# Values and gate of a retention head in one product by tokens, 512 columns wide, in two passes over four joint weight slabs

## The chip, the cores and the metric

The kernel runs on one core of a Trainium2 chip (trn2). The metric is device microseconds of one execution. Engines are called as in the profile: PE is TensorE's matmul, PEld its weight load, DVE is VectorE, ACT is ScalarE, POOL is GpSimd, SP is SyncE.

## The reference

Two layers of a backbone on 512 latent tokens and 128 context tokens (640 in all, five tiles of 128), width 1024. The part that matters here is the retention branch, four heads a layer, each with q and k of width 128 and values and gate of width 256:

```python
rq, rk, rv, rg, nq, nk, nv = project_in(hm, w_in)
y, s_f, s_b = retention_bidir(rq, rk * k_scale, rv, log_g, s0_f, s0_b)
mu = mean(y); var = mean(square(y - mu))            # over a head's 256 values
yn = (y - mu) * rsqrt(var + EPS) * gn_gain
y_ret = silu(rg) * yn
```

The gate's silu, a row's inverse deviation and the gain of a channel are factors of the same element, so they can be multiplied in any order.

## The kernel before

Every float32 product is three: each operand is split into a high part and the rest (`hi`, `lo`), and PE adds hi x hi, hi x lo and lo x hi (`product`, lines 464 to 466). The high part is an ACT copy, the low part a DVE subtraction.

Weights come in slabs of 128 x 1024 (512 KB). SP loads them, in the order of use, into a ring that has four places while the heads run; a load waits until PE is done with the slab that had the place. For each slab ACT writes `wh` (line 1080) and DVE `wl` (line 1499). Both do so at fixed places in their own programs, wherever `split()` stands. An engine works off its program in order, so a split waits for all that is written ahead of it. PE waits for `w_lo` of a slab before the first product that uses it.

A head has six slabs. On PE: the q column and the k column (`column`, output by channels, 48 products of 320 tokens each); `turn_head`, ten transposes that turn the normalised y of the head before from tokens to channels; `values` (two slabs, both waited for at its start; output by tokens, 120 products of 256 columns); then scores of keys and queries (`score`, in the order 4, 0, 1, 2, 3) with a gate column behind the second and another behind the fourth; the state (`st`, into tp); the context tile's output; and the big product of scores and values with the cross terms of the old state, 24 x 3 products of 256 columns into one unit. `unit` stands for two PSUM tiles of two banks each, which PE takes in turn; a taker waits until the other engines have released it.

DVE and ACT work beside it. When the q and k columns end, ACT copies them to SBUF, swaps halves for the rotation, and DVE rotates (lines 1709 to 1712); both split q and k, and the two decayed copies of q (`qdh`, `qdl`). DVE's `head_norm` multiplies the turned y of the head before by gain and gate. At the start of a head DVE also takes the statistics of y (`head_stats`) and scales it (`head_scaled`) after ACT's root (`head_root`); before these it computes two pieces of the modulation (`modulation`, line 1599) from the weights `w_ada`, in heads 1 to 3 of a layer. POOL loads those weights, two places deep, in a queue that reads, per head:

```python
g.wait_ge(s0_ready, h)
g.dma_start(s0r[:, :, :], state_in[h]).then_inc(s0_in, 16)
if h % RH:
    modulation(7 if h % RH == 1 else 5)
g.wait_ge(st_ready, h + 1)
g.dma_start(state_out[h], st[:, :, :]).then_inc(st_saved, 16)
```

`st_ready` is given by ACT's copy of `st` out of PSUM. DVE's first `modulation(2)` of a head stands ahead of `head_stats`.

Of the kernel before, what the change touches and what calls it, by code (L numbers as in the profile page):

```python
# [119 lines left out]
def build(nc, x_in, w_main, w_first, w_ada, params, decay, state_in, ctx_k, ctx_v, biases, ccol, cvec,  # L120
# [3 lines left out]
    with ctx:  # L124
# [78 lines left out]
        sg = r0("sg", [P, 2, T]); st = r0("st", [P, 2, DV]); xf = r0("xf", [P, 2, NS])  # L203
# [133 lines left out]
        unit_hi, const_in, cv_load, const_set, ada_done, cs_ready, mod_ready = sems("unit_hi const_in cv_load const_set ada_done cs_ready mod_ready")  # L337
# [4 lines left out]
        lg_e, lg_z, dst_ready, dexp_ready, swap_ready, roped, qk_hi, qk_ready = sems("lg_e lg_z dst_ready dexp_ready swap_ready roped qk_hi qk_ready")  # L342
        qd_full, qd_hi, qd_ready, s0_in, s0_hi, s0_ready = sems("qd_full qd_hi qd_ready s0_in s0_hi s0_ready")
# [115 lines left out]
        def _(pe):  # L459
# [51 lines left out]

            def turn_tile():
# [78 lines left out]
            for l in range(DEPTH):  # L591
# [12 lines left out]
                for h in range(RH):  # L604
# [39 lines left out]


# [3 lines left out]
                    u = U.take()  # L649
                    pe.wait_ge(s0_ready, heads.count + 1)  # L650
                    pe.wait_ge(qd_ready, heads.count + 1)
                    for t in range(4):
                        out = u[:, t // 2, t % 2 * DV:(t % 2 + 1) * DV]
                        for i in range(4):
                            if t == 0:
                                pe.wait_ge(p_ready, heads.count * 5 + i + 2)
                            at_ = slice(i * NS + t * P, i * NS + (t + 1) * P)
                            product(out, (ph[:, at_], pl[:, at_]), (vh[:, i, :], vl[:, i, :]), i == 0, False)
                        for d in range(2):
                            at_ = slice(t * P, (t + 1) * P)  # L660
                            mm = product(out, (qdh[:, d, at_], qdl[:, d, at_]), (s0h[:, d, :], s0l[:, d, :]), False, d == 1)
                    U.give(mm)
# [407 lines left out]
        def _(act):  # L1070
# [46 lines left out]

            act.wait_ge(cv_load, 16)
# [23 lines left out]
            for l in range(DEPTH):  # L1142
                act.wait_ge(const_in, (l + 1) * CONSTS)
                for h in range(RH):
# [12 lines left out]
                    for n, (to, sw, scale) in enumerate(((qs, qsw, 1.0), (ks, ksw, K_SCALE))):  # L1157
# [9 lines left out]
                        if h and n:  # L1167
                            U.add()
# [17 lines left out]
                    for d in range(2):  # L1186
                        act.activation(kz[:, d, :], tp[0][:, 0:P], ACT.Copy, scale=zh[:, d:d + 1])
# [9 lines left out]
                    def gate_c(c):  # L1197
                        u = U.get()
                        U.release(act.activation(halves(sg[:, c, :]), u[:, :, 0:HALF], ACT.Silu))

                    p_split(0)
                    p_split(1)
                    gate_c(0)
# [3 lines left out]
                    gate_c(1)  # L1207
                    p_split(4)
                    split()
# [279 lines left out]
        def _(dve):  # L1489
# [193 lines left out]
            for l in range(DEPTH):  # L1683
                dve.wait_ge(const_in, (l + 1) * CONSTS)
                for h in range(RH):
# [76 lines left out]
                    if h:  # L1762
                        modulation(1)
# [468 lines left out]
```

## Time and profile before

| | |
|---|---|
| median of 3 runs | 2224.93 us (2220.21 to 2231.70) |
| profiled execution | 2224.93 us, span 2223.2 us |
| mean granted clock of PE | 0.987 |
| instructions in the span | 34106 |
| main weights (raw<-w_main) | 276 DMAs of 512 KB, 4.1 us from issue to landing |

The span is from the first to the last instruction of the profiled execution; its own time, 1.7 us longer, is what compares with the runs. The layers' heads lie from 56 to 285 us and from 1155 to 1385 us of the span. A granted clock of 1.00 is 2.4 GHz and one of 0.50 is 1.2 GHz; a window's value is the mean over it.

### The profile page before, as it was taken

Reading aid. Unit: us, or ns where it says so; the run is one execution under the profiler, and the core shown is the slowest. Engines: PE = TensorE matmul, PEld = TensorE weight load, DVE = VectorE, ACT = ScalarE, POOL = GpSimd, SP = SyncE. Lnnn points to the kernel's source line nnn. Section 1 sums busy time; section 2 is a strip of 40 time slices with the busy share of each in tenths; the row PEclk is TensorE's granted clock in tenths of the full one; section 3 lists DMA queues with packets and bytes.
Section 4 is the critical chain, followed back from the end, with each engine's and each line's share of the span. In section 5 each row is a group of like instructions: output and inputs, shape, how many; then the busy total and the mean of one; then the engine's idle time right before and its main releaser. Section 6 shows DMA issues by size and latency. Waiting matters only on the chain. (4 is left out here: it accounts for less than half of the span.)

```text
span 2223.2 us, 34106 instructions
## 1 busy us (share of the span) xinstructions
PE 2139.6 (96%) x14080; PEld 2029.8 (91%) x14080; DVE 1562.2 (70%) x2451; ACT 927.7 (42%) x1462; POOL 112.7 (5%) x208
## 2 busy tenths in 40 slices
PE   5999999999998999999979999999999989999997
PEld 3999999999978899999869999999999888999996
DVE  5677766477757787887776776755764557787785
ACT  4644432466243433333365454325653433333332
POOL 1000000110000000000000000111100000000000
PEclk9999999999999999999989999999999999999998
DMA  7333244234344222222323332542233411222223
GB/s 278 118 108 111 91 166 141 100 99 149 101 133 158 67 77 87 85 77 95 142 109 114 114 114 82 171 148 78 89 115 70 178 57 58 95 76 81 91 76 133
DMA packets 62955, 246.22 MB, mean 111 GB/s; under 512 B 8080, under 2 KB 8112, under 8 KB 60240
## 3 DMA queue, kind: packets, MB, share of 16 engines
q1 hardware_dynamic: 41040, 153.12, 20.9%
q0 software_dynamic: 21760, 90.91, 11.7%
q8 instruction: 112, 1.84, 0.3%
q14 instruction: 43, 0.35, 0.1%
HBM read 230.34 MB, written 13.66 MB: 110 GB/s over the span
## 5 line engine op out<-in xcount | busy, mean ns | idle before, releaser
L1499 DVE TENSOR_TENSOR wl<-raw,wh 128x1024 fp32r<-128x1024 f32 x204 | 247.1, 1222 | 148.7 <-ACT wh L1080 145.9
L476 PE MATMUL unit<-hmh,wh 128*128 128x320 f32 x1152 | 348.1, 310 | 2.9 <-DVE sig L1978 2.6
L477 PE MATMUL unit<-hml,wh 128*128 128x320 f32 x1152 | 347.4, 309 | 0.0
L1080 ACT ACTIVATE wh<-raw 128x1024 fp32r<-128x1024 f32 x204 | 210.0, 1050 | 128.1 <-DMA raw<-w_main 128.1
L479 PE MATMUL unit<-hmh,wl 128*128 128x320 f32 x1152 | 263.1, 310 | 0.0
L1599 DVE CUSTOM_DVE_ANT_0 junk<-ada,csb,par 128x1024 f32<-128x1024 f32 x160 | 205.6, 1285 | 29.1 <-DMA ada<-w_ada 9.0
L476 PEld LDWEIGHTS unit<-hmh,wh 128*128 128x128 f32 x1152 | 216.9, 188 | 4.1 <-issue 3.4
L477 PEld LDWEIGHTS unit<-hml,wh 128*128 128x128 f32 x1152 | 216.9, 188 | 0.7
L464 PE MATMUL unit<-wh,hmh 128*128 128x256 f32 (+1 forms) x640 | 201.6, 315 | 9.5 <-DVE t L1525 3.6
L466 PE MATMUL unit<-wh,hml 128*128 128x256 f32 (+1 forms) x640 | 199.8, 312 | 0.0
L465 PE MATMUL unit<-wl,hmh 128*128 128x256 f32 (+1 forms) x640 | 199.6, 312 | 0.0
L479 PEld LDWEIGHTS unit<-hmh,wl 128*128 128x128 f32 x1152 | 193.0, 188 | 0.0
L464 PE MATMUL unit<-wh,hidh 128*128 128x512 f32 x440 | 173.8, 395 | 9.1 <-DVE wl L1499 9.1
L465 PE MATMUL unit<-wl,hidh 128*128 128x512 f32 x440 | 172.9, 393 | 0.0
L466 PE MATMUL unit<-wh,hidl 128*128 128x512 f32 x440 | 172.8, 393 | 0.0
L464 PE MATMUL unit<-hmh,wh 128*128 128x320 f32 (+2 forms) x384 | 126.3, 329 | 14.5 <-DVE hml L1509 14.5
L464 PEld LDWEIGHTS unit<-wh,hmh 128*128 128x128 f32 x640 | 123.1, 192 | 18.4 <-DVE t L1525 4.4
L466 PEld LDWEIGHTS unit<-wh,hml 128*128 128x128 f32 x640 | 122.9, 192 | 7.1
L465 PEld LDWEIGHTS unit<-wl,hmh 128*128 128x128 f32 x640 | 123.1, 192 | 6.5
L465 PE MATMUL unit<-hml,wh 128*128 128x320 f32 (+2 forms) x384 | 121.8, 317 | 0.0
L466 PE MATMUL unit<-hmh,wl 128*128 128x320 f32 (+2 forms) x384 | 121.6, 317 | 0.0
L464 PEld LDWEIGHTS unit<-wh,hidh 128*128 128x128 f32 x440 | 83.6, 190 | 26.5 <-issue 9.6
(435 smaller groups left out, 5257.9 us busy)
## 6 DMA issues: line engine op xcount, KB each, us to landing
raw<-w_main SPq DMA_DIRECT2D x276, 512.0 KB, 4.1
ada<-w_ada POOLq DMA_DIRECT2D x80, 512.0 KB, 4.3
first<-w_first SPq DMA_DIRECT2D x8, 1024.0 KB, 19.3
x<-x_keep POOLq DMA_DIRECT2D x3, 2560.0 KB, 9.5
bias<-biases POOLq DMA_DIRECT2D x32, 192.0 KB, 2.7
x<-x POOLq DMA_DIRECT2D x2, 2560.0 KB, 12.4
x_keep<-x POOLq DMA_DIRECT2D x10, 512.0 KB, 2.9
bias<-biases POOLq DMA_DIRECT2D x16, 256.0 KB, 4.1
```

The costliest lines, as they stand in the source:

```text
L464: pe.matmul(out, a[0], b[0], start=first, stop=False)
L465: pe.matmul(out, a[0], b[1], start=False, stop=False)
L466: return pe.matmul(out, a[1], b[0], start=False, stop=last)
L476: pe.matmul(u[:, h, 0:n], a[0], xs[h][0], start=f, stop=False)
L477: pe.matmul(u[:, h, 0:n], a[0], xs[h][1], start=False, stop=False)
L479: mm = pe.matmul(u[:, h, 0:n], a[1], xs[h][0], start=False, stop=z)
L1080: act.activation(wh[slot[i]][:, :], raw[slot[i]][:, :], ACT.Copy).then_inc(w_hi[slot[i]], 1)
L1499: dve.tensor_tensor(wl[slot[i]][:, :], raw[slot[i]][:, :], f32(wh[slot[i]][:, :]), ALU.subtract)\
L1599: a = dve.tensor_tensor_reduce(junk[:, :], ada[ada_slot[i]][:, :], csb[:, which, :], 1.0, par[:, l, B_ADA + chunk:B_ADA + chunk + 1], ALU. ...
```

## The change

The 256 columns of a head's values and the 256 of its gate are joined: four slabs of 256 rows x 512 columns (a, b, c, d below) in place of two of values and two of gate. Pass one takes token tiles 0 and 1 through a, b, c and d; pass two (`late_tiles`) takes tiles 2, 3 and 4 through them, the scores between its parts. Tile 4 goes into `tp[0]`. The gate comes out by tokens, as y does, so DVE multiplies y by it in `head_scaled`, and `head_norm` is left with the gain alone and moves to ACT. The big product moves ahead of state and context tile. POOL's program and SP's are unchanged.

On PE:

```diff
+            def values_and_gate(out, t, n, part):
+                hi, lo = part
+                for k in range(2 * n, 2 * n + 2):
+                    a = [m[:, k, t * P:(t + 1) * P] for m in (hmh, hml)]
+                    mm = product(out, a, (hi[:, k % 2, :], lo[:, k % 2, :]), k == 0, k == KD - 1)
+                return mm
...
                         column()
                         column()
                         turn_head()
-                    values()
+                    parts = []
+                    u = U.take()
+                    for n in range(4):
+                        parts.append(slab(512)[1:])
+                        for t in range(2):
+                            mm = values_and_gate(u[:, t, :], t, n, parts[n])
+                    U.give(mm)
+                    late = U.take()
+                    U.add()
+                    def late_tiles(n):
+                        for t in (2, 3):
+                            mm = values_and_gate(late[:, t - 2, :], t, n, parts[n])
+                        if n == 3:
+                            mm.then_inc(unit_ready, 1)
+                        mm = values_and_gate(tp[0][:, :], 4, n, parts[n])
+                        mm.then_inc(last_psum, 1)
+                        slab_done.append((last_psum, heads.count * 4 + n + 1))
+                    late_tiles(0)
                     pe.wait_ge(qk_ready, heads.count * 2 + 2)
-                    pe.transpose(tp[0][:, 0:P], ks[:, NS:T], ident[:, :]).then_inc(kt_ready, 1)
+                    pe.wait_ge(st_ready, heads.count)
+                    pe.transpose(tp[1][:, 0:P], ks[:, NS:T], ident[:, :]).then_inc(kt_ready, 1)
...
                     score(0)
                     score(1)
-                    column()
+                    late_tiles(1)
                     score(2)
                     score(3)
-                    column()
+                    late_tiles(2)
+                    late_tiles(3)
                     score(4)
+                    u = U.take()
+                    pe.wait_ge(s0_ready, heads.count + 1)
+                    pe.wait_ge(qd_ready, heads.count + 1)
+                    out = [u[:, t // 2, t % 2 * DV:(t % 2 + 1) * DV] for t in range(4)]
+                    for pair in ((0, 2), (1, 3)):
+                        for t in pair:
+                            for d in range(2):
+                                at_ = slice(t * P, (t + 1) * P)
+                                product(out[t], (qdh[:, d, at_], qdl[:, d, at_]), (s0h[:, d, :], s0l[:, d, :]), d == 0, False)
+                        for i in range(4):
+                            pe.wait_ge(p_ready, heads.count * 5 + i + 2)
+                            if i == 2:
+                                pe.wait_ge(unit_free[(U.count - 1) % 2], (U.count - 1) // 2 + 1)
+                            for t in pair:
+                                at_ = slice(i * NS + t * P, i * NS + (t + 1) * P)
+                                mm = product(out[t], (ph[:, at_], pl[:, at_]), (vh[:, i, :], vl[:, i, :]), False, i == 3)
+                    U.give(mm)
                     pe.wait_ge(kz_ready, heads.count + 1)
+                    pe.wait_ge(last_ready, heads.count + 1)
                     for d in range(2):
                         mm = product(tp[1][:, d * DV:(d + 1) * DV], (kzh[:, d, :], kzl[:, d, :]),
                                      (vh[:, 4, :], vl[:, 4, :]), True, True)
                     mm.then_inc(st_psum, 1)
                     u = U.take()
                     pe.wait_ge(p_ready, heads.count * 5 + 1)
                     U.give(product(u[:, 0, 0:DV], (ph[:, 4 * NS:], pl[:, 4 * NS:]), (vh[:, 4, :], vl[:, 4, :]), True, True))
-                    u = U.take()
-                    pe.wait_ge(s0_ready, heads.count + 1)
-                    pe.wait_ge(qd_ready, heads.count + 1)
-                    for t in range(4):
-                        out = u[:, t // 2, t % 2 * DV:(t % 2 + 1) * DV]
-                        for i in range(4):
-                            if t == 0:
-                                pe.wait_ge(p_ready, heads.count * 5 + i + 2)
-                            at_ = slice(i * NS + t * P, i * NS + (t + 1) * P)
-                            product(out, (ph[:, at_], pl[:, at_]), (vh[:, i, :], vl[:, i, :]), i == 0, False)
-                        for d in range(2):
-                            at_ = slice(t * P, (t + 1) * P)
-                            mm = product(out, (qdh[:, d, at_], qdl[:, d, at_]), (s0h[:, d, :], s0l[:, d, :]), False, d == 1)
-                    U.give(mm)
```

On ACT (its waits and the order of the rest as the second pair of orders below shows):

```diff
+            def head_norm(h):
+                u = U.get()
+                l = (heads.count - 1) // RH
+                if h == 0 and l:
+                    act.wait_ge(x_saved, l * (TILES + 1) * 16)
+                gain = [par[:, l, GN + h * 2 + c:GN + h * 2 + c + 1] for c in range(2)]
+                for c in range(2):
+                    a = act.activation(yret[:, h * 2 + c, 0:NS], u[:, c, :], ACT.Copy, scale=gain[c])
+                U.release(a)
+                for c in range(2):
+                    a = act.activation(yret[:, h * 2 + c, NS:T], sc[0][:, c * P:(c + 1) * P], ACT.Copy, scale=gain[c])
+                a.then_inc(yret_ready, 1)
...
-                            U.add()
+                            head_norm(h - 1)
...
                     act.activation(qdh[:, 1, :], ksw[:, :], ACT.Copy).then_inc(qd_hi, 1)
-                    u = U.get()
-                    hi_of_unit(vh[:, 0:4, :].rearrange("p (a b) n -> p a (b n)", a=2), u[:, :, :])
+                    split()
+                    def values_and_gate(ts, view):
+                        act.activation(sg[:, ts, :], view[:, :, DV:], ACT.Silu)
+                        hi_of_unit(vh[:, ts, :], view[:, :, 0:DV])
+                    values_and_gate(slice(0, 2), U.get()[:, :, :])
                     U.add()
-                    u = U.get()
-                    hi_of_unit(vh[:, 4, :], u[:, 0, 0:DV])
-                    U.add()
-                    split()
                     act.wait_ge(s0_in, (heads.count + 1) * 16)
```

On DVE:

```diff
                 for t in range(TILES):
-                    a = dve.tensor_scalar(y[:, t, :], y[:, t, :], y_mv[:, t, 0:1], y_rs[:, t:t + 1], ALU.subtract, ALU.mult)
-                a.then_inc(yn_scaled, 1)
...
+                    dve.tensor_scalar(y[:, t, :], y[:, t, :], y_mv[:, t, 0:1], y_rs[:, t:t + 1], ALU.subtract, ALU.mult)
+                dve.drain()
+                dve.tensor_tensor(y[:, :, :], y[:, :, :], sg[:, :, :], ALU.mult).then_inc(yn_scaled, 1)
...
                         if h and n:
-                            head_norm(h - 1)
+                            U.add()
...
                     lo(qdl[:, 1, :], ksw[:, :], qdh[:, 1, :]).then_inc(qd_ready, 1)
+                    split()
                     wait_hi()
                     u = U.get()
-                    U.release(lo(vl[:, 0:4, :].rearrange("p (a b) n -> p a (b n)", a=2), u[:, :, :],
-                                 vh[:, 0:4, :].rearrange("p (a b) n -> p a (b n)", a=2)))
-                    wait_hi()
-                    u = U.get()
-                    U.release(lo(vl[:, 4, :], u[:, 0, 0:DV], vh[:, 4, :]))
-                    split()
+                    U.release(lo(vl[:, 0:2, :], u[:, :, 0:DV], vh[:, 0:2, :]))
                     dve.wait_ge(s0_hi, heads.count + 1)
                     lo(s0l[:, :, :], s0r[:, :, :], s0h[:, :, :]).then_inc(s0_ready, 1)
...
                     split(2)
                     if h:
                         modulation(1)
+                    wait_hi()
+                    u = U.get()
+                    U.release(lo(vl[:, 2:4, :], u[:, :, 0:DV], vh[:, 2:4, :]))
                     dve.drain()
                     decay_(4)
                     p_lo(4)
+                    wait_hi()
+                    lo(vl[:, 4, :], tp[0][:, 0:DV], vh[:, 4, :]).then_inc(last_ready, 1)
                     split()
-                    U.add(4)
+                    U.add(2)
```

And where the slabs are laid out:

```diff
-        parts += [slabs_of(q[:, a], P), slabs_of(k[:, a], P), slabs_of(v[:, b], 256, 4), slabs_of(g[:, b], P)]
+        parts += [slabs_of(q[:, a], P), slabs_of(k[:, a], P), slabs_of(np.concatenate([v[:, b], g[:, b]], 1), 512, 2)]
```

`split()` takes the next slab in order, and the sixth slab of a head (d; before, the second gate slab) falls to the split that stands near the decayed copies of q. On DVE this is how it stands in head 2 of layer 0, where `wl_52` is that slab's low half, `qdl` the low parts of the decayed q, `vl` those of the values, and `s0l` of the old state. Before:

```order
L1509 TENSOR_TENSOR qdl<-qsw,qdh 128x512
L1509 TENSOR_TENSOR qdl<-ksw,qdh 128x512
L1509 TENSOR_TENSOR vl<-unit,vh 128x1024
L1509 TENSOR_TENSOR vl<-unit,vh 128x256
L1499 TENSOR_TENSOR wl_52<-raw_56,wh_60 128x1024
L1509 TENSOR_TENSOR s0l<-s0r,s0h 128x512
```

And now:

```order
L1554 TENSOR_TENSOR qdl<-qsw,qdh 128x512
L1554 TENSOR_TENSOR qdl<-ksw,qdh 128x512
L1544 TENSOR_TENSOR wl_52<-raw_56,wh_60 128x1024
L1554 TENSOR_TENSOR vl<-unit,vh 128x512
L1554 TENSOR_TENSOR s0l<-s0r,s0h 128x512
L1765 TENSOR_TENSOR pst<-sc,dst 128x128
```

The slab's low half is one place behind the last `qdl` instead of three; it is still behind all of the work on q and k.

On ACT this is the end of head 1 of layer 0 and the start of head 2: `ph` are the high parts of the scores, `wh` of a slab, `y<-unit` 128x1024 is the copy of the big product, `y<-unit` 128x256 that of the context tile, and `st` the state for which POOL waits. Before:

```order
L1199 ACTIVATE sg<-unit 128x640
L1195 ACTIVATE ph<-pst 128x512
L1080 ACTIVATE wh_59<-raw_55 128x1024
L1212 ACTIVATE st<-tp 128x512
L1214 ACTIVATE y<-unit 128x256
L1219 ACTIVATE y<-unit 128x1024
L1148 ACT_TABLE_LOAD
```

And now:

```order
L1243 ACTIVATE ph<-pst 128x512
L1225 ACTIVATE sg<-tp 128x256
L1116 ACTIVATE vh<-tp 128x256
L1112 ACTIVATE wh_59<-raw_55 128x1024
L1260 ACTIVATE y<-unit 128x1024
L1263 ACTIVATE st<-tp 128x512
L1265 ACTIVATE y<-unit 128x256
```

The copy of `st` stood ahead of the big product's and now stands behind it. The values and gate of the late tiles (`sg`, `vh`) are between the scores' high parts.

## Rows read from the trace of the kernel before

**Rows 1.** The page: busy time, share of the span and instructions of each engine.

```profile
PE 2139.6 (96%) x14080; PEld 2029.8 (91%) x14080; DVE 1562.2 (70%) x2451; ACT 927.7 (42%) x1462; POOL 112.7 (5%) x208
```

**Rows 2.** Busy time of the engines, granted clock, DMA, over the four heads of layer 0.

```profile
56.00:300.00 244.00, 243.32 (x1786) 240.19 (x1785) 175.16 (x297) 119.58 (x175) 15.44 (x28) 1.00 0.34 112
```

**Rows 3.** Order of time, PE: start, duration; products 256, 320 and 512 columns wide.

```profile
59.19 0.28 PE L466 MATMUL unit<-wh,hml 128*128 128x256 f32 x1
...
73.22 0.29 PE L466 MATMUL unit<-wh,hml 128*128 128x256 f32 x1
...
74.49 0.32 PE L476 MATMUL unit<-hmh,wh 128*128 128x320 f32 x1
...
80.66 0.31 PE L476 MATMUL unit<-hmh,wh 128*128 128x320 f32 x1
...
748.22 0.40 PE L464 MATMUL unit<-wh,hidh 128*128 128x512 f32 x1
...
752.30 0.39 PE L464 MATMUL unit<-wh,hidh 128*128 128x512 f32 x1
```

**Rows 4.** Order of time, PE: end of the k column of head 2, and the turn.

```profile
157.50 0.31 PE L476 MATMUL unit<-hmh,wh 128*128 128x320 f32 x1
...
171.58 1.03 PE L600 MATMUL unit<-ident,y 128*128 128x128 f32 x8
```

**Rows 5.** Order of time, DVE: head 2, from the last modulation to the q decays.

```profile
173.46 1.23 DVE L1499 TENSOR_TENSOR wl<-raw,wh 128x1024 fp32r<-128x1024 f32 x1 [0.79 <-ACT wh L1080]
174.60 1.40 DVE L1648 SCALAR_TENSOR_TENSOR yret<-unit,par,sg 128x512 f32<-128x512 f32 x2
...
176.44 0.68 DVE L1709 TENSOR_TENSOR ks<-ks,rope 128x512 f32<-128x512 f32 x1
...
177.80 0.69 DVE L1712 TENSOR_TENSOR ks<-ks,ksw 128x512 f32<-128x512 f32 x1
...
183.15 0.68 DVE L1509 TENSOR_TENSOR qdl<-ksw,qdh 128x512 fp32r<-128x512 f32 x1
```

**Rows 6.** Order of time, ACT: the same stretch of head 2.

```profile
174.15 0.63 ACT L1166 ACTIVATE ksw<-ks 64x512 f32<-64x512 f32 x1
...
181.90 0.61 ACT L1174 ACTIVATE qdh<-ksw 128x512 fp32r<-128x512 f32 x1
```

**Rows 7.** Order of time, PE and DVE: head 0 of layers 0 and 1.

```profile
58.88 0.35 PE L464 MATMUL unit<-wh,hmh 128*128 128x256 f32 x1 [0.53 <-ACT qs L1160]
...
70.23 0.69 DVE L1509 TENSOR_TENSOR qdl<-ksw,qdh 128x512 fp32r<-128x512 f32 x1
...
1157.30 0.55 PE L464 MATMUL unit<-wh,hmh 128*128 128x256 f32 x1 [3.35 <-DVE wl L1499]
...
1169.56 0.69 DVE L1509 TENSOR_TENSOR qdl<-ksw,qdh 128x512 fp32r<-128x512 f32 x1
```

**Rows 8.** Order of time, ACT, POOL and DVE: end of head 0, start of head 1.

```profile
93.05 0.58 ACT L1212 ACTIVATE st<-tp 128x512 f32<-128x512 f32 x1
...
93.92 0.55 POOL L1001 DMA_DIRECT2D state_out<-st  x1 [41.84 <-ACT st L1212]
...
99.58 1.28 DVE L1599 CUSTOM_DVE_ANT_0 junk<-ada,csb,par 128x1024 f32<-128x1024 f32 x1 [3.14 <-DMA ada<-w_ada]
...
100.83 1.03 ACT L1219 ACTIVATE y<-unit 128x1024 f32<-128x1024 f32 x1 [5.12 <-PE unit L466]
...
107.31 0.30 ACT L1116 ACTIVATE y_sd<-y_mv,epsc 128x5 f32<-128x5 f32 x1 [0.18 <-DVE y_mv L1630]
```

**Rows 9.** PE after waits: order of time; then windows, PEclk being the granted clock.

```profile
701.89 0.39 PE L476 MATMUL unit<-hmh,wh 128*128 128x320 f32 x1 [2.59 <-DVE sig L1978]
...
1113.87 1.09 PE L522 MATMUL tp<-ident,xs 128*128 128x128 f32 x8 [2.33 <-DVE xs L1539]
...
701.90:707.90 6.00, 6.00 (x30) 6.00 (x31) 4.57 (x5) 3.21 (x4) 0.00 (x0) 0.72 0.00 0
1113.90:1119.90 6.00, 6.00 (x31) 5.04 (x31) 3.72 (x4) 4.86 (x13) 0.00 (x0) 1.00 0.00 1
```

More of the change, by code:

```diff
@@ L1186, in _ @@
                     for d in range(2):
-                        act.activation(kz[:, d, :], tp[0][:, 0:P], ACT.Copy, scale=zh[:, d:d + 1])
+                        act.activation(kz[:, d, :], tp[1][:, 0:P], ACT.Copy, scale=zh[:, d:d + 1])
                     act.drain()
@@ L1206, in _ @@
                     split(2)
-                    gate_c(1)
+                    values_and_gate(slice(2, 4), U.get()[:, :, :])
+                    U.add()
                     p_split(4)
+                    act.wait_ge(last_psum, (heads.count + 1) * 4)
+                    values_and_gate(slice(4, 5), tp[0][:, :].unsqueeze(1))
                     split()
+                    if h == 0:
+                        act.wait_ge(csb_in, (l + 1) * 16)
+                        act.activation(csb[:, :, :], csb[:, :, :], ACT.Silu).then_inc(cs_ready, 1)
+                    u = U.get()
+                    U.release(act.activation(y[:, 0:4, :], u[:, :, :].rearrange("p a (b n) -> p (a b) n", b=2), ACT.Copy))
                     act.wait_ge(st_psum, heads.count + 1)
@@ L1214, in _ @@
                     U.release(act.activation(y[:, 4, :], u[:, 0, 0:DV], ACT.Copy))
-                    if h == 0:
-                        act.wait_ge(csb_in, (l + 1) * 16)
-                        act.activation(csb[:, :, :], csb[:, :, :], ACT.Silu).then_inc(cs_ready, 1)
-                    u = U.get()
-                    U.release(act.activation(y[:, 0:4, :], u[:, :, :].rearrange("p a (b n) -> p (a b) n", b=2), ACT.Copy))
                     heads.add()
@@ L1232, in _ @@
                         if j == 0 and c == 1:
-                            U.add()
-                        if j == 0 and c == 1:
+                            head_norm(RH - 1)
                             act.wait_ge(yret_ready, heads.count - 1)
@@ L1637, in head_scaled @@
                 for t in range(TILES):
-                    a = dve.tensor_scalar(y[:, t, :], y[:, t, :], y_mv[:, t, 0:1], y_rs[:, t:t + 1], ALU.subtract, ALU.mult)
-                a.then_inc(yn_scaled, 1)
-            def head_norm(h):
-                u = U.get()
-                if h == 0 and layer.count:
-                    dve.wait_ge(x_saved, layer.count * (TILES + 1) * 16)
-                gain = [par[:, layer.count, GN + h * 2 + c:GN + h * 2 + c + 1] for c in range(2)]
-                for c in range(2):
-                    a = dve.scalar_tensor_tensor(out=yret[:, h * 2 + c, 0:NS], in0=u[:, c, :], scalar=gain[c],
-                                                 in1=sg[:, c, 0:NS], op0=ALU.mult, op1=ALU.mult)
-                U.release(a)
-                for c in range(2):
-                    a = dve.scalar_tensor_tensor(out=yret[:, h * 2 + c, NS:T], in0=sc[0][:, c * P:(c + 1) * P], scalar=gain[c],
-                                                 in1=sg[:, c, NS:T], op0=ALU.mult, op1=ALU.mult)
-                a.then_inc(yret_ready, 1)
+                    dve.tensor_scalar(y[:, t, :], y[:, t, :], y_mv[:, t, 0:1], y_rs[:, t:t + 1], ALU.subtract, ALU.mult)
+                dve.drain()
+                dve.tensor_tensor(y[:, :, :], y[:, :, :], sg[:, :, :], ALU.mult).then_inc(yn_scaled, 1)
             for t in range(TILES):
@@ L1706, in _ @@
                         if h and n:
-                            head_norm(h - 1)
+                            U.add()
                         dve.wait_ge(swap_ready, heads.count * 2 + n + 1)
@@ L1763, in _ @@
                         modulation(1)
+                    wait_hi()
+                    u = U.get()
+                    U.release(lo(vl[:, 2:4, :], u[:, :, 0:DV], vh[:, 2:4, :]))
                     dve.drain()
@@ L1784, in _ @@
                         if j == 0 and c == 1:
-                            head_norm(RH - 1)
+                            U.add()
                             dve.wait_ge(st_saved, heads.count * 16)
```

10 lines of the change are left out of this document (3 added, 7 removed).

## Prediction

> **What bounds the kernel now.** I read the page first: PE is busy for 96% of the span and no other engine for more than 70% [rows 1]. The windows of layer 0's four heads sharpen this: PE works 243.32 of 244.00 us, at full clock [rows 2]. In the heads every microsecond taken from PE is won, and every wait put in front of it is lost in full. Then I read PE in order of time for the distance from one product's start to the next. From the 118 products 256 columns wide it is (73.22 - 59.19) / 117 = 0.120 us; from seven groups of six 320 wide (80.66 - 74.49) / 42 = 0.147; from 19 that are 512 wide (752.30 - 748.22) / 18 = 0.227 [rows 3]. At 2.4 GHz the columns alone would be 0.107, 0.133 and 0.213, so each product carries about 13 ns whatever its width. Last I read DVE, ACT and POOL around a head's start, for when each thing that PE will ask for is ready. The profiled execution took 2224.93 us (span 2223.2), which is also the median.
>
> Below, a to d are the four joint slabs, Q is the start of a head's q column, K = Q + 14.08 (157.50 to 171.58) the end of its k column [rows 4], and E the end of the product of scores and values.
>
> **Part 1, PE's work.** Before, values and gate are 120 products x 0.120 + 96 x 0.147 = 28.5 us a head. After, they are 120 x 0.227 = 27.2. That is 1.3 us less in each of 8 heads, 10 us in all. The Trainium skill, TensorE: Matmul & The Clock Gate, section "Wait — 56ns, not 53.3ns?", gives a fixed cost of about 2.5 ns a product. By that the 96 products fewer would save 0.24 us a head; the trace shows 13 ns, and the sum goes by the trace.
>
> **Part 2, the last joint slab is late.** Pass one takes tiles 0 and 1 through all four slabs, 12 products or 2.72 us a slab. Before, two slabs occupied PE for 14.4 us ahead of the first gate slab, and the fourth was not wanted until after two scores and a column. Now d is wanted 8.2 us after pass one begins: at K + 1.04 (the turn) + 0.1 + 8.16 = K + 9.3. On DVE its low half stands behind the low parts of q with its decays, which need the rotated k, the end of a long exchange with ACT.
>
> In head 2 that exchange ran so: low half of c at 173.46, head_norm until 176.44, rotation of k, its last step at 177.80, last decayed low part at 183.15 [rows 5]. From the step at 177.80 to the end of that low part (183.83) are 6.0 us. head_norm leaves DVE, so the rotation can start at 173.46 + 1.15 = 174.6, but not before ACT's swap ends at 174.78 [rows 6]: 174.8, 1.6 us earlier. ACT now does head_norm behind the swap: two of 512 columns and two of 128, about 1.6 us, over by 176.4, and the high part of q until 177.1, just ahead of its use. So decays end at 182.2, d's low half at 182.2 + 1.2 = 183.4. With the hand-over to PE this is 183.6, K + 12.0. Its high half on ACT starts after the row at 181.90, now 180.3, and is no later. The new multiplication of y by the gate (1280 columns, 1.5 us by the slope from 0.69 at 512 to 1.23 at 1024 [rows 5]) costs nothing here: the root before it comes 0.5 us sooner, and DVE idled 0.79 us ahead of c. Without both, d is 0.8 us later.
>
> PE thus waits 2.7 us at d. From there 12 + 72 products are left, 19.0 us. What the clock does after such a wait: after one of 2.59 us the granted clock over the next 6 us was 0.72, that is 1.2 GHz for part of it, which costs 0.28 x 6 = 1.6 us; after one of 2.33 us it stayed at 1.00 [rows 9]. The wait is about 2.6 as the profile counts it, nearest the first row, so I take 1.6; the other end is 0. Values and gate end at K + 12.0 + 19.0 + 1.6 = K + 32.6, where before they ended at K + 1.1 + 28.5 = K + 29.6: **+3.0 us**.
>
> Head 0 has no turn and starts pass one right behind its columns, so it waits longer. Layer 0: the last decayed low part starts at 70.23; d's low half ends 0.61 + 1.23 later, at 72.1, and PE goes on at 72.2, to end at 72.2 + 20.6 = 92.8. Before it was 58.88 + 28.5 = 87.4: **+5.4**. Layer 1: 1169.56 + 1.9 = 1171.5, and 1192.1; before 1157.30 + 28.5, and 1.6 for the clock after that wait of 3.35, 1187.4: **+4.7** [rows 7]. The wait for the second value slab, which both stood ahead of the first product, softens into the later one.
>
> **Part 3, the end of a head.** State and context now follow the big product instead of leading it, 0.72 + 0.36 = 1.08 us of PE. The next q column needs the unit that this product filled. ACT's copy starts 0.2 us after its end and takes 1.03 [rows 8]; with the hand-over PE can go on at E + 1.35. That is **+0.3** in each of 8 head ends, and Q = E + 1.4.
>
> **Part 4, a queue behind the state.** On POOL the loads of w_ada for head 1 stand behind state_out and the next state, and state_out waits for ACT's copy of st. Before, ACT made that copy at 93.05 to 93.63, long before E at 100.63, and DVE's first modulation began at 99.58, having waited 3.14 us for its load: 5.95 us from copy to load [rows 8]. Now the copy comes after that of y, E + 1.15 to E + 1.73, and the load lands at E + 7.7 = Q + 6.3 instead of Q - 1.05. DVE does two modulations, then the statistics; ACT's root waits for these (0.18 us before), and ACT reaches q and k only behind it. All of that moves 7.35 us: the root from Q + 6.7 to Q + 14.0; y is scaled by Q + 16.3 and multiplied by Q + 17.8. The turn wants it at Q + 14.1, so PE waits 3.8 us there, and DVE is behind: low half of b Q + 17.8, rotation of q, one modulation until Q + 24.0, low half of c until Q + 25.2, last rotation step of k Q + 26.5, and 6.0 + 1.2 later d: Q + 33.8. Values and gate end at Q + 33.8 + 20.6 = Q + 54.4; before Q + 15.2 + 28.5 = Q + 43.7: **+10.7** in head 1 of each layer. Heads 2 and 3 have two loads taken ahead by the seven of head 1, and their next one is wanted only behind the rotation of q at Q + 13; it hides there.
>
> The rest is covered. Table loads are as many. The big product begins with its cross terms and the keys of tiles 0 and 1, 24 products or 2.9 us for its first pair of outputs, and DVE splits the late tiles' values meanwhile. ACT, with 119.58 of 244 us of work [rows 2], has room for head_norm behind head 3.
>
> **Sum.** Head 0: 5.4 + 4.7. Head 1: 2 x 10.7. Heads 2 and 3: 4 x 3.0. Head ends: 8 x 0.3. Together 45.9, on 2224.93: **2271 us**, 2.1% slower. The saving of part 1 is inside these differences.
>
> **Rivals.**
> The loads are not late (B): had POOL been free of the state, head 1 would cost as heads 2 and 3, 2 x 7.7 less: 2255. For it speaks that contention was heavier around the old copy than it will be around the new one; against, that the row's 3.14 us shows DVE already waiting for just this. Chance 0.12.
> The clock stays up in heads 2 and 3: 4 x 1.6 less, 2265. It is inside the forecast's own range, 2260 to 2279.
> The slab is in time (C), and it ends faster: only part 1 is left with the head ends, 2224.93 - 10.2 + 2.4 = 2217. It needs d's low half 2.7 us sooner in heads 2 and 3 and some 5 sooner in head 0. head_norm's move gives only 1.6, and head 0 has none to move. Chance 0.06.
> The two nearly cancel (S): d waits only in head 0, and the w_ada loads hide: 2224.93 + 10.1 + 2.4 - 6 x 1.3 = 2230. Chance 0.04.
> Width gives little (W): if most of the 13 ns went with the shape of the neighbours and not with the number of products, part 1 would give 2 us instead of 10: 2279. The same 13 ns at three widths are against. Chance 0.03. By the fixed cost in the Trainium skill (TensorE: Matmul & The Clock Gate, the same section) it would be this case.
> A further wait (D): if late tiles' values, the p parts or the b slab also come late by 1 to 2 us a head, 2283 or more. Chance 0.08.
> That leaves 0.67 for the forecast.
>
> **Numbers.** The range reaches from B to the top of the forecast: 2252 to 2282. A change of 0.5%, 11 us, is about what a measurement of this kernel can tell from none. Faster by more 0.05, within it 0.06, slower 0.89.
>
> **What would show it.** Joint products 0.227 us apart. Once a head a wait of PE for the low half of a slab (wl), 2.6 us in heads 2 and 3, some 5 in the others, always with 12 products of pass one to go. A wait of the turn for y in head 1 of both layers only, 3.8 us, with a longer wait of DVE for w_ada ahead of it. A wait of 0.1 to 0.3 for ACT's copy of y at head ends. Granted clock below 1.00 in the heads. I would be wrong if DVE's order let d's low half pass ahead, if loads landed some 5 us sooner after the state's copy, or if a wait I took as covered (score parts, late values) showed up.

## The result, and the profile after

Measured in the same runs, the kernel before took 2224.99 us (median of 4, 2220.21 to 2231.7) and the changed one **2271.05 us** (median of 4, 2267.11 to 2272.32): ratio 1.0196, 95% interval 1.0173 to 1.0219, so it is 2% slower. The prediction was 2271. The profiled execution took 2271.47 us (span 2269.7, against 2223.2).

I read the page first, with the windows of layer 0's four heads behind it. The columns are those of [rows 1] and [rows 2]: in the windows, length, busy us of PE, PEld, DVE, ACT and POOL, granted clock, share of the DMA engines, GB/s.

```profile
PE 2151.0 (95%) x13312; PEld 1995.7 (88%) x13312; DVE 1558.5 (69%) x2435; ACT 939.5 (41%) x1510; POOL 111.7 (5%) x208
```

```profile
56.00:300.00 244.00, 223.92 (x1232) 197.77 (x1231) 164.69 (x280) 114.52 (x183) 12.77 (x24) 0.96 0.29 96
```

PE has 768 products fewer than in [rows 1] and yet is not busy for less time: 2151.0 against 2139.6 us. Over the heads it worked 223.92 of 244.00 us, where in [rows 2] it worked 243.32, and the granted clock is 0.96 instead of 1.00. So the loss is of two kinds: PE stands still in a place where it never did, and part of the time it is slow. The list of PE's waits says for what it stands still (in total, times, longest):

```profile
PE unit L465 <- DVE wl L1544: 38.5, 11, 5.0
...
PE unit L609 <- DVE y L1684: 8.9, 2, 5.4
```

Before, the first of these was smaller, and the second is in no row of the list:

```profile
PE unit L464 <- DVE wl L1499: 12.5, 3, 5.0
```

**Head by head.** The first product of a q column that follows a head's end marks the next one's start (Q in the prediction). In order of time, PE: heads 1, 2 and 3 of layer 0, the column behind head 3, and head 1 of layer 1:

```profile
106.56 0.38 PE L477 MATMUL unit<-hmh,wh 128*128 128x320 f32 x1
...
175.84 0.38 PE L477 MATMUL unit<-hmh,wh 128*128 128x320 f32 x1
...
236.25 0.38 PE L477 MATMUL unit<-hmh,wh 128*128 128x320 f32 x1
...
295.00 0.38 PE L477 MATMUL unit<-hmh,wh 128*128 128x320 f32 x1
...
1229.55 0.38 PE L477 MATMUL unit<-hmh,wh 128*128 128x320 f32 x1
```

And of the kernel before, head 1 and the column behind head 3; head 2's start is the row at 157.50 in [rows 4]:

```profile
100.63 0.31 PE L476 MATMUL unit<-hmh,wh 128*128 128x320 f32 x1
...
271.25 0.31 PE L476 MATMUL unit<-hmh,wh 128*128 128x320 f32 x1
```

Before, a head is 56.87 us long, (271.25 - 100.63) / 3. The changed kernel's heads 1, 2 and 3 of layer 0 take 69.28, 60.41 and 58.75. With the others read in the same way, the whole difference of the heads is:

| | head 0 | head 1 | head 2 | head 3 | sum |
|---|---|---|---|---|---|
| layer 0, predicted | +5.7 | +11.0 | +3.3 | +3.3 | 23.3 |
| layer 0, measured | +5.9 | +12.4 | +3.5 | +1.9 | 23.8 |
| layer 1, predicted | +5.0 | +11.0 | +3.3 | +3.3 | 22.6 |
| layer 1, measured | +5.5 | +11.5 | +1.7 | +3.5 | 22.2 |

(A head end's 0.3 us is in each predicted value. Layer 1's head 0 is measured as the row at 1229.55 against 1200.31 before, less the 23.75 carried over from layer 0, so it takes in what lies between the layers.) That makes 45.9 us both times, and the two spans differ by 46.5. The single heads are off by up to 1.4 us upward and 1.6 downward.

### The profile page after: what moved, and what is told of

It reads as the page before. It is cut to its first block, busy times and chain, and to the rows that moved or that the text cites. A ratio compares the mean times of both kernels' runs of the same rounds, so it can differ in the third digit from the quotient of the medians.

```text
span 2269.7 us, 32618 instructions
## 1 busy us (share of the span) xinstructions
PE 2151.0 (95%) x13312; PEld 1995.7 (88%) x13312; DVE 1558.5 (69%) x2435; ACT 939.5 (41%) x1510; POOL 111.7 (5%) x208
## 4 chain that ended last, share of the span: by engine, by line
PE 82%; DVE 8%; ACT 4%; DMA 2%; issue 2%; DVEq 1%; ACTq 0%; POOL 0%; POOLq 0%
PE unit L465 12%; PE unit L467 11%; PE unit L466 11%; PE unit L477 7%; PE unit L480 7%; PE unit L478 7%; PE tp L467 4%; PE tp L465 4%; PE tp L466 4%; PE sc L465 4%; PE sc L466 4%; PE sc L467 4%; DVE junk L1644 2%; DVE wl L1544 1%; PE tp L773 1%
## 5 line engine op out<-in xcount | busy, mean ns | idle before, releaser
L477 PE MATMUL unit<-hmh,wh 128*128 128x320 f32 x896 | 271.6, 311 | 4.0 <-DVE sig L2009 2.6
L478 PE MATMUL unit<-hml,wh 128*128 128x320 f32 x896 | 270.5, 310 | 0.0
L465 PE MATMUL unit<-wh,hmh 128*128 128x512 f32 (+1 forms) x576 | 219.6, 381 | 35.1 <-DVE wl L1544 29.4
L466 PE MATMUL unit<-wl,hmh 128*128 128x512 f32 (+1 forms) x576 | 215.4, 374 | 0.0
L467 PE MATMUL unit<-wh,hml 128*128 128x512 f32 (+1 forms) x576 | 215.3, 374 | 0.0
L480 PE MATMUL unit<-hmh,wl 128*128 128x320 f32 x896 | 204.8, 310 | 0.0
L477 PEld LDWEIGHTS unit<-hmh,wh 128*128 128x128 f32 x896 | 168.7, 188 | 5.8 <-issue 5.8
L478 PEld LDWEIGHTS unit<-hml,wh 128*128 128x128 f32 x896 | 168.8, 188 | 0.0
L480 PEld LDWEIGHTS unit<-hmh,wl 128*128 128x128 f32 x896 | 150.3, 188 | 0.0
L467 PEld LDWEIGHTS unit<-wh,hml 128*128 128x128 f32 x576 | 113.3, 197 | 19.4
```

Source lines behind the costliest of these rows:

```text
L465: pe.matmul(out, a[0], b[0], start=first, stop=False)
L466: pe.matmul(out, a[0], b[1], start=False, stop=False)
L467: return pe.matmul(out, a[1], b[0], start=False, stop=last)
L477: pe.matmul(u[:, h, 0:n], a[0], xs[h][0], start=f, stop=False)
L478: pe.matmul(u[:, h, 0:n], a[0], xs[h][1], start=False, stop=False)
L480: mm = pe.matmul(u[:, h, 0:n], a[1], xs[h][0], start=False, stop=z)
```

## The experiments

Two waits of PE are accused: for slab d, which DVE splits too late, and for y at the turn, which goes back to POOL's loads of w_ada behind the state. My theory is that each costs what the prediction says and that nothing else was lost. The first rival is that another wait comes up behind one that is removed. The second is that the width of the products, and not their order, sets what a head costs. In the runs of the experiments the kernel before had a median of 2227.44 us for the first four, and 2227.74 for the last three.

**1. Slab d split ahead of q and k.** The last `split()` of the head's start moves from behind the decayed copies to behind k's rotation, on both engines.

```diff
@@ ScalarE @@
+                    split()
                     for n, (to, of) in enumerate(((qh, qs), (kh, ks))):
...
                     act.activation(qdh[:, 1, :], ksw[:, :], ACT.Copy).then_inc(qd_hi, 1)
-                    split()
@@ VectorE @@
+                    split()
                     for n, (to, of, hi) in enumerate(((ql, qs, qh), (kl, ks, kh))):
...
                     lo(qdl[:, 1, :], ksw[:, :], qdh[:, 1, :]).then_inc(qd_ready, 1)
-                    split()
```

> The changed kernel with one edit: the split of the fourth joint slab (d) stands ahead of the splits of q and k on ACT and DVE, behind the rotation of k, instead of behind the decayed copies of q. Theory 1 (d's low half is late because of its place in DVE's program): PE's waits for wl with 12 products of pass one to go vanish in all eight heads. They were 4.6 and 4.1 us in head 0, 3.5 and 4.4 in head 1, 2.7 four times in heads 2 and 3, 29.4 us together, and PE ran at 1.2 GHz after six of them, 1.6 us each. So 29.4 + 9.6 less, 2271 to about 2232. The turn's waits in head 1 (5.4 and 3.5 us) stay, and a wait of some 2 us for slab c in head 0 of layer 1. Rival 1 (d is late because its load or the ACT half is late, or because everything on DVE is behind PE): the wait only changes its place, to d's load or to the scores for ql and kl, and the time stays above 2255.

Measured: 2228.16 us (2226.39 to 2232.34, 10 runs), ratio to before 1.0008 (0.9998 to 1.0017), so no difference from before. PE, turns of head 1 in the two layers and starts of heads 2 and 3:

```profile
118.08 1.33 PE L609 MATMUL unit<-ident,y 128*128 128x128 f32 x5 [5.12 <-DVE y L1684]
...
161.92 0.39 PE L477 MATMUL unit<-hmh,wh 128*128 128x320 f32 x1
...
217.67 0.38 PE L477 MATMUL unit<-hmh,wh 128*128 128x320 f32 x1
...
1217.75 1.27 PE L609 MATMUL unit<-ident,y 128*128 128x128 f32 x7 [3.63 <-DVE y L1684]
```

No wait for d is left in any head; in head 0 of layer 1 the one for slab c stays (1.98 us, not shown). A head without another wait is 217.67 - 161.92 = 55.75 us long: 1.1 us **shorter** than before, and 4.7 or 3.0 shorter than heads 2 and 3 of the changed kernel. Head 1 keeps its wait at the turn. Some 43 us of the kernel's time was this one place in the order, which hid the gain of part 1. The expectation had 39, to 2232. Its 29.4 us of waits held the 2.05 for c, which stayed: the eight waits for d are 27.3. Its six falls of the clock at 1.6 us are too small: by the granted clocks behind them they make 13.4 (see part 2 below). Together 40.7; the rest is not traced.

**2. The loads of w_ada early.** Their count per layer is kept, but two are issued ahead of head 0's state_out, so that DVE's first loads of head 1 no longer stand behind the state.

```diff
                     g.dma_start(s0r[:, :, :], state_in[h]).then_inc(s0_in, 16)
-                    if h % RH:
-                        modulation(7 if h % RH == 1 else 5)
+                    modulation(5 if h % RH else 2)
                     g.wait_ge(st_ready, h + 1)
                     g.dma_start(state_out[h], st[:, :, :]).then_inc(st_saved, 16)
```

> The changed kernel with one edit on POOL alone: the first two loads of w_ada for head 1 stand ahead of the wait for the state's copy in head 0 (2 and 5 loads in heads 0 and 1 in place of 0 and 7). Theory 1 (the loads stand behind the state's copy, which now comes after the big product): the turn's waits in head 1 of both layers vanish (5.4 and 3.5 us), DVE's wait of 11.7 us for w_ada too, and d's wait in head 1 becomes that of heads 2 and 3, 2.7 us. By the prediction's price 2 x 7.7 less: 2271 to about 2256. Rival 2 (head 1 is slow because y's statistics come late for another cause, such as y copied late, or the added multiplication): the turn still waits over 2 us, and the time stays above 2264.

Measured: 2252.56 us (2250.85 to 2253.09, 4 runs), ratio 1.0119 (1.0105 to 1.0133), 18.5 us less than the changed kernel (expected: 15.4 less). PE, starts of heads and waits for d in layer 0 (head 3's, at 251.92, is not shown):

```profile
106.52 0.38 PE L477 MATMUL unit<-hmh,wh 128*128 128x320 f32 x1
...
132.81 0.50 PE L465 MATMUL unit<-wh,hmh 128*128 128x512 f32 x1 [2.68 <-DVE wl L1543]
...
166.87 0.39 PE L477 MATMUL unit<-hmh,wh 128*128 128x320 f32 x1
...
193.16 0.50 PE L465 MATMUL unit<-wh,hmh 128*128 128x512 f32 x1 [2.68 <-DVE wl L1543]
...
225.63 0.38 PE L477 MATMUL unit<-hmh,wh 128*128 128x320 f32 x1
...
286.03 0.38 PE L477 MATMUL unit<-hmh,wh 128*128 128x320 f32 x1
```

The wait at the turn is gone, and head 1 now waits for d like the others. These three heads have the same wait to 0.01 us, 2.68, and yet take 60.35, 58.76 and 60.40 us. Over the 6 us behind the three waits the granted clock was 0.72, 1.00 and 0.72 (not shown), in the order of these lengths.

**3. Both.** The edits of 1 and 2 together.

> Both edits together: slab d split ahead of the splits of q and k, and two loads of w_ada ahead of the wait for the state. Theory 1 (these two are all of the loss, and the width saves 1.3 us a head): what is left is the saving of 10.2 us, less 0.3 us at each of eight head ends: 2225 - 10.2 + 2.4 = 2217, and it is faster than the kernel before by 0.35%. With a wait for slab c in head 0 of layer 1 in place of the one for b before, within 1 us of that. Rival 3 (two passes over joint slabs cost PE something else too, in pitch or in other waits): 2225 or more. Rival W (width gives 2 us instead of 10): 2225.

Measured: **2214.34 us** (2211.66 to 2216.92, 5 runs), ratio 0.9947 (0.9933 to 0.9960); once more, with the later kernels, 2215.87 us (2213.91 to 2216.69, 4 runs), ratio 0.9942 (0.9928 to 0.9956). It beats both kernels, the one before by about 0.55%; the expectation was 2217. Of the second of these runs, the windows of layer 0's heads, and the starts of head 1 and of the column behind head 3:

```profile
56.00:300.00 244.00, 241.83 (x1419) 218.75 (x1418) 174.56 (x290) 128.29 (x204) 13.88 (x26) 1.00 0.34 114
```

```profile
100.12 0.38 PE L477 MATMUL unit<-hmh,wh 128*128 128x320 f32 x1
...
267.45 0.39 PE L477 MATMUL unit<-hmh,wh 128*128 128x320 f32 x1
```

A head takes (267.45 - 100.12) / 3 = 55.78 us. Against 56.87 that is 1.09 less: part 1's saving, less the 0.3 us of the head's end. Eight heads make 8.7 us of it, and the two profiled spans differ by 9.5 (2223.2 and 2213.7). The medians differ by 13.1 and 11.9; where the rest lies is not shown. The repeated kernel's expectation was:

> The kernel of e3_both_early once more, unchanged, as the base beside which the next two kernels are measured. It should come out at about 2214 us again (2211 to 2217); its head period, from the turn of k in one head to that in the next, should again be 55.8 us in heads 1 to 3.

**4. head_norm's gain back on VectorE.** It is 3's opposite: the changed kernel with more work put on the way to d. ScalarE's two calls of `head_norm` become `U.add()`, and VectorE multiplies with the gain where it did before.

```diff
 (ScalarE)                        if h and n:
-                            head_norm(h - 1)
+                            U.add()
 (VectorE)                        if h and n:
-                            U.add()
+                            head_norm(h - 1)
```

> The changed kernel with head_norm (the gain alone) put back on DVE, at the place where it stood before. Theory 1: DVE then reaches the rotation of k 1.6 us later in heads 1 to 3, so d is that much later too: six waits of PE longer by 1.6 us, 9.6 in all, and the clock falls after those that left it up, at most 2 x 1.6: 2281 to 2284. Rival 4 (the rotation of k is bound by ACT's swap and not by DVE, so that the move of head_norm gave nothing): 2271.

Measured: 2281.69 us (2280.87 to 2282.99, 4 runs), ratio 1.0252 (1.0238 to 1.0266). PE, head 2:

```profile
206.91 0.50 PE L465 MATMUL unit<-wh,hmh 128*128 128x512 f32 x1 [4.02 <-DVE wl L1544]
```

The wait for d is 4.02 us in place of 2.72. So head_norm's move is worth 1.3 us there and in head 3 (3.99 in place of 2.67), where the prediction and the expectation had 1.6; in head 1 the wait grew by 1.6 and 1.8. d stands and falls with the chain of q and k on VectorE.

**5. y copied in two halves.** On top of 3: the big product goes through its token tiles in the order 0, 1, 2, 3, and ScalarE copies the first two when they are done and the other two at the end (not shown).

```diff
-                    for pair in ((0, 2), (1, 3)):
-                        for t in pair:
+                    for t in range(4):
...
+                        if t == 1:
+                            mm.then_inc(y_half, 1)
...
+                    act.wait_ge(y_half, heads.count + 1)
+                    act.activation(y[:, 0:2, :], U.tile()[:, 0, :].rearrange("p (b n) -> p b n", b=2), ACT.Copy)
```

> e3_both_early, with the big product ordered token tile by token tile (0, 1, 2, 3) instead of in the pairs (0, 2) and (1, 3), and ScalarE copying the first half of y when tiles 0 and 1 are done and the second at the end. The head's end: TensorE goes on 1.35 us after its last big product, since the q column of the next head waits for ScalarE's copy of 1024 columns; before it was 0.3 us less. If that copy's length is what the head's end costs, the halves take some 0.3 us out of each head: 8 x 0.3 = 2.4 us, about 2212 us, with a head period of 55.5 us. Rival: the q column is tied to something else than the copy's length (the last products' own order, the turn of the accumulators), then the period stays at 55.8 us and the time at 2214 us. A second rival is on the other side: a tile's first products now need the last parts of p and of the values at once, and TensorE waits for them inside the big product, which puts the period over 55.8 us and the time over 2214 us.

Measured: 2218.55 us (2216.93 to 2221.4, 6 runs), ratio 0.9956 (0.9943 to 0.9969); 3 beside it had 0.9942 (0.9928 to 0.9956), so the intervals overlap and the medians are 2.7 us apart. PE and ScalarE, end of head 1, a place in head 2, and the start of head 3:

```profile
155.55 0.28 PE L467 MATMUL unit<-vh,pl 128*128 128x256 f32 x1
...
155.87 0.60 ACT L1262 ACTIVATE y<-unit 128x512 f32<-128x512 f32 x1 [3.72 <-PE unit L467]
...
156.75 0.31 PE L477 MATMUL unit<-hmh,wh 128*128 128x320 f32 x1
...
204.78 0.39 PE L465 MATMUL unit<-vh,ph 128*128 128x256 f32 x1 [0.38 <-DVE pl L1556]
...
212.80 0.31 PE L477 MATMUL unit<-hmh,wh 128*128 128x320 f32 x1
```

The first theory's effect is there: the copy takes 0.60 us instead of 1.02, and the q column follows the last big product (155.55) by 1.20 us, without a wait; in the changed kernel it was 106.56 - 105.07 = 1.49. But at 204.78 PE waits 0.38 us inside the big product for the low part of a score, in each of the eight heads (3.0 us in the list of waits). From the start of the product before it, at 204.12 (not shown), this product starts 0.66 us later where the others are 0.12 apart, so 0.54 us is lost there and 0.29 won at the end. The head is 212.80 - 156.75 = 56.05 us long, 0.27 more. It is the rival on the other side that came true: the pairs had covered a late part.

**6. The joint products in two of 256 columns.** On top of 3, with the same weights, slabs and waits. Each of the two products loads its weights itself.

```diff
-                    mm = product(out, a, (hi[:, k % 2, :], lo[:, k % 2, :]), k == 0, k == KD - 1)
+                    for c in (slice(0, DV), slice(DV, 2 * DV)):
+                        mm = product(out[:, c], a, (hi[:, k % 2, c], lo[:, k % 2, c]), k == 0 and c.start == 0, k == KD - 1 and c.start > 0)
```

> e3_both_early, with each joint product of 512 columns issued as two of 256 (values, then gate) with the same weights, slabs, waits and accumulator: only the width of the instruction is undone. A head has 120 such products. At the pitches of the trace of before (0.120 us at 256, 0.227 at 512) two halves cost 0.240 in place of 0.227: 120 x 0.0133 x 8 heads = 12.8 us, about 2227 us, and a head period of 57.4 us. Rival: the width itself gives nothing and the gain of the change's first part comes from dropped products or weight loads elsewhere, then the time stays near 2214 us. Second rival: the weights loaded twice for the same product cost more than they hide, then it is over 2235 us.

Measured: 2229.53 us (2225.59 to 2232.79, 10 runs), ratio 1.0005 (0.9994 to 1.0015), 13.7 us more than 3. PE, starts of heads 1 and 3 of layer 0:

```profile
101.89 0.39 PE L477 MATMUL unit<-hmh,wh 128*128 128x320 f32 x1
...
216.42 0.38 PE L477 MATMUL unit<-hmh,wh 128*128 128x320 f32 x1
```

(216.42 - 101.89) / 2 = 57.27 us a head, 1.49 more than 55.78. For 120 products that is 12.4 ns each, 11.9 us in the eight heads, of the 13.7; the rest is not traced. So the gain of the changed kernel's first part comes with the number of instructions, 960 products and 960 weight loads more here. Which of the two costs the 12.4 ns, this run doesn't separate.

## Why the prediction was right, and where its sizes were off

**What bounds the kernel.** PE without a gap in the heads: confirmed from the other side. Where the two waits are gone (3), PE again works 241.83 of 244 us instead of 223.92, and the profiled span is 56.0 us shorter than the changed kernel's.

**Part 1, -10 us.** Right. Two joint products of head 0, in order of time, with 31 between them:

```profile
59.22 0.39 PE L465 MATMUL unit<-wh,hmh 128*128 128x512 f32 x1
...
66.48 0.39 PE L467 MATMUL unit<-wh,hml 128*128 128x512 f32 x1
```

They are (66.48 - 59.22) / 32 = 0.227 us apart, and 6 measured 1.49 us a head for the halved width. The Trainium skill, TensorE: Matmul & The Clock Gate, section "Wait — 56ns, not 53.3ns?", puts a product's fixed cost at about 2.5 ns. By that, as an estimate, 6 would have cost 120 x 0.0025 x 8 = 2.4 us; its heads show 11.9, so here the trace decides. The saving is real but was not to be seen in the result until experiment 3.

**Part 2, slab d late.** Right in the mechanism: the wait is for the low half of a slab, once in each head, behind the second decayed low part. VectorE in head 2, then PE:

```profile
194.60 0.69 DVE L1742 TENSOR_TENSOR ks<-ks,ksw 128x512 f32<-128x512 f32 x1
...
200.26 0.68 DVE L1554 TENSOR_TENSOR qdl<-ksw,qdh 128x512 fp32r<-128x512 f32 x1
200.86 1.22 DVE L1544 TENSOR_TENSOR wl<-raw,wh 128x1024 fp32r<-128x1024 f32 x1
```

```profile
202.13 0.51 PE L465 MATMUL unit<-wh,hmh 128*128 128x512 f32 x1 [2.72 <-DVE wl L1544]
...
262.54 0.50 PE L465 MATMUL unit<-wh,hmh 128*128 128x512 f32 x1 [2.67 <-DVE wl L1544]
...
1324.21 0.50 PE L465 MATMUL unit<-wh,hmh 128*128 128x512 f32 x1 [2.71 <-DVE wl L1544]
...
1382.97 0.50 PE L465 MATMUL unit<-wh,hmh 128*128 128x512 f32 x1 [2.68 <-DVE wl L1544]
```

The low half starts right behind that part, at 200.86, and ends at 202.08; PE goes on 0.05 us later. From the last rotation step at 194.60 to the end of the second decayed low part (200.94) are 6.3 us, where 6.0 were predicted: VectorE waits 0.37 us in between for ScalarE's high part of q (at 195.66, not shown), which now stands behind head_norm and which the prediction had just in time. The waits are 2.67 to 2.72 against 2.7.

The size that was off is **the clock's 1.6 us after each of the waits for d**. In heads 2 and 3 it was paid two times of four. The windows of 6 us behind these four waits:

```profile
202.13:208.13 6.00, 6.00 (x19) 4.75 (x20) 0.33 (x1) 1.45 (x3) 0.00 (x0) 0.72 0.00 0
...
262.54:268.54 6.00, 6.00 (x26) 4.99 (x27) 1.29 (x2) 1.61 (x3) 0.00 (x0) 1.00 0.00 0
...
1324.21:1330.21 6.00, 6.00 (x26) 4.99 (x27) 1.29 (x2) 1.61 (x3) 0.00 (x0) 1.00 0.00 0
...
1382.97:1388.97 6.00, 6.00 (x19) 4.76 (x20) 0.49 (x1) 1.60 (x3) 0.00 (x0) 0.72 0.00 0
```

0.72 after the waits of 2.72 and 2.68, 1.00 after those of 2.67 and 2.71. Where it fell, PE soon went on at 1.2 GHz (two products at 204.31 and 204.73, not shown, are 0.42 us apart instead of 0.23), and the head took 60.4 us; where it stayed, 58.75. The price of one such fall, 1.66 us, is about what the prediction took from the row with 0.72 in [rows 9]. That it would come each time was wrong, by 2 x 1.6 = 3.2 us, in the direction of too slow.

In head 0 the waits were 4.59 (layer 0) and 2.05 for c with 4.07 for d (layer 1), and the heads cost +5.9 and +5.5 where +5.7 and +5.0 were expected. That the wait in layer 1 "softens into the later one" was true in part only: 2.05 us stayed at c, of a wait of 3.35 before. Here a fall was dearer than 1.6 us. Behind the wait of 4.59:

```profile
71.45:77.45 6.00, 6.00 (x15) 4.73 (x16) 0.00 (x0) 0.47 (x1) 0.00 (x0) 0.53 0.00 0
```

0.47 x 6 is 2.8 us, and it was 0.53 in layer 1 as well, 1.2 us more than predicted each time. That head 0 still came out close is in part a cancellation: PE went on 0.8 us sooner than forecast in both layers (71.45 against 72.2, and 1194.46 against 1171.5 + 23.75).

**Part 3, a head's end, +0.3.** The q column starts at 106.56; the last big product starts at 105.07 and the next one would have followed it by 0.12: E = 105.19, and E + 1.37 is 0.02 from the prediction. 5 shows that it is the length of ScalarE's copy.

**Part 4, POOL behind the state, +10.7 in head 1.** Right in each link, and mis-sized in two: the load in layer 0, the clock in layer 1. In order of time, ScalarE, POOL, VectorE, ScalarE, PE:

```profile
106.31 0.59 ACT L1263 ACTIVATE st<-tp 128x512 f32<-128x512 f32 x1
...
107.19 0.55 POOL L1033 DMA_DIRECT2D state_out<-st  x1 [55.46 <-ACT st L1263]
...
108.26 1.06 POOL L1016 DMA_DIRECT2D ada<-w_ada  x2
...
114.57 1.28 DVE L1644 CUSTOM_DVE_ANT_0 junk<-ada,csb,par 128x1024 f32<-128x1024 f32 x1 [11.68 <-DMA ada<-w_ada]
...
122.31 0.30 ACT L1148 ACTIVATE y_sd<-y_mv,epsc 128x5 f32<-128x5 f32 x1 [9.86 <-DVE y_mv L1674]
...
126.24 1.33 PE L609 MATMUL unit<-ident,y 128*128 128x128 f32 x5 [5.37 <-DVE y L1684]
...
141.76 0.68 PE L465 MATMUL unit<-wh,hmh 128*128 128x512 f32 x1 [3.48 <-DVE wl L1544]
```

The copy of st ends at 106.90; POOL, which had waited 55.46 us for it, sends the state and only then asks for w_ada; VectorE has waited 11.68 us when it comes. ScalarE's root waits 9.86 us for the statistics, where in [rows 8] it was 0.18. Then y is multiplied by the gate and the turn has stood for 5.37 us. The Trainium skill, TensorE: Matmul & The Clock Gate, section "Architectural detail: the array is 16× 32×32, not 1× 128×128", says of the engines' queues that "GPSIMD is per-Q7 strict FIFO", first in, first out; by that the loads cannot pass the waiting state, and this trace agrees: they follow it by 1.07 us (107.19 to 108.26), and come early once they stand ahead of it (2).

The step that was mis-sized in layer 0 is **the time from the copy to the load**. I took 5.95 us from [rows 8]; in layer 0 it was 114.57 - 106.90 = 7.67, in layer 1 this:

```profile
1229.30 0.59 ACT L1263 ACTIVATE st<-tp 128x512 f32<-128x512 f32 x1
...
1235.73 1.29 DVE L1644 CUSTOM_DVE_ANT_0 junk<-ada,csb,par 128x1024 f32<-128x1024 f32 x1 [9.86 <-DMA ada<-w_ada]
...
1247.39 1.37 PE L609 MATMUL unit<-ident,y 128*128 128x128 f32 x7 [3.53 <-DVE y L1684]
...
1262.92 0.79 PE L465 MATMUL unit<-wh,hmh 128*128 128x512 f32 x1 [4.41 <-DVE wl L1544]
```

The copy ends at 1229.89; 1235.73 - 1229.89 = 5.84. The wait at the turn follows it: 5.37 and 3.53 us, 1.84 apart for 1.83 in the load, against 3.8 predicted. The head ended 1.4 and 0.5 us later than predicted. In layer 0 that is the load. In layer 1 the load was on time and PE went on with d at Q + 33.4, 0.4 us sooner than forecast; there the excess is the clock behind that wait, 0.55 over 6 us (shown below), 2.7 us in place of 1.6. The waits for d in head 1, 3.48 and 4.41, were shorter than "some 5": PE came to d later, since behind the turn's wait the granted clock was 0.55 and 0.72 over 6 us (not shown). That fall cost nothing more, as PE had to wait for d anyway. A like difference between layers was there in experiment 1 (5.12 and 3.63), so it is no chance of one execution. In layer 0 the first load takes 6.3 us from its issue at 108.26, in layer 1 3.9 from 1231.82 (not shown). Why is open: I made no run that takes the other transfers away.

**The sum.** Its total, 2270.8 before rounding, was within 0.3 us of the median, closer than its terms were, and that is luck. Of the 12.8 us that eight falls of the clock were to cost, 13.4 came: two falls were missing (3.2 less), and three were dearer (3.5 more; two in head 0, one in head 1). Taken by heads, 2 and 3 took 2.6 less than predicted, head 1 1.9 more and head 0 0.7 more. These cancel.

Of the rivals, B (loads not late) would be 2255 us, and 2, which makes it true by force, gave 2252.56; C (slab in time, loads in time) would be 2217, and 3 gave 2214.34. The kernel before was 2.5 us slower in those runs than in the ones behind the forecast. Taken as differences from it, 2 is 25.1 us slower where B had 30.5, and 3 is 13.1 faster where C had 7.8. So the terms hold one at a time to about 5 us and not better. The conditions of B and C were not met in the change as it was made. No further wait (D) of any weight was found, and W falls with 6.

## What to carry to other kernels

When products are merged, what they read is wanted earlier than before, by as much as the work that stood between them; ask for each operand where it stands in the order of the engine that makes it, not only how long it takes. Two small moves of order turned +2.0% into -0.5% here. A load that stands in a queue behind a store inherits every delay of the store's source: count it among the followers of whatever moves that source.

## What the runs showed of the hardware beyond that

The clock after a wait is not a function of the wait's length alone. Of ten waits of 2.67 to 2.72 us for d (four in the changed kernel, six in 2), five were followed by a granted clock of 0.72 over 6 us (a head of 60.4 us) and five by 1.00 (58.8). After the one of 4.41 us at 1262.92 this was:

```profile
1262.92:1268.92 6.00, 6.00 (x15) 4.75 (x16) 0.00 (x0) 0.47 (x1) 0.00 (x0) 0.55 0.00 0
```

0.55: nearly all of the six microseconds at half speed. But the four waits of 3.99 to 4.02 us in 4 were followed by 0.72 to 0.74 (not shown). A sum over such waits is best made with a lower and an upper price.
